# Column sums of K's and Q's squares in several places instead of one, in a hybrid DeltaNet layer

### What does this kernel compute?

```python
def l2_normalize(x):
    return x * lax.rsqrt(jnp.sum(x * x, axis=-1, keepdims=True) + RMS_EPS)

def dn_prepare(qkv, b, a, conv_w, a_log, dt_bias):
    qkv = jax.nn.silu(dwconv_centred(qkv, conv_w)).astype(jnp.float32)
    q, k, v = jnp.split(qkv, 3, axis=-1)
    q = l2_normalize(q.reshape(bsz, length, DN_HEADS, DN_HEAD_DIM)) * (DN_HEAD_DIM ** -0.5)
    k = l2_normalize(k.reshape(bsz, length, DN_HEADS, DN_HEAD_DIM))
    ...
    g = -jnp.exp(a_log) * jax.nn.softplus(a + dt_bias)

def gated_delta_chunked(q, k, v, g, beta, s0):
    gc = jnp.cumsum(to_chunks(g), axis=-1)
    ...
    def step(s, xs):
        u_i, w_i, qg_i, qk_i, kd_i, gl_i = xs
        v_new = u_i - jnp.einsum('bhcd,bhde->bhce', w_i, s)
        o_i = jnp.einsum('bhcd,bhde->bhce', qg_i, s) + jnp.einsum('bhij,bhje->bhie', qk_i, v_new)
        s = s * gl_i[..., None, None] + jnp.einsum('bhcd,bhce->bhde', kd_i, v_new)
        return s, o_i
    s_fin, o = lax.scan(step, s0, (u, w, qg, qk, kd, g_last))
```

### Which lines change?

Q's sums of a head, eight matmuls in slot 2 of step 2, go in pairs to slots (1, 1), (1, 2), (2, 0) and (2, 2), each ahead of the slot's projections. K's ten sums of the next head, ahead of the projections of slot 1 of step 4, go in groups of 4, 3 and 3 behind the projections of slots (4, 1), (4, 2) and (5, 0). The square root, the reciprocal, the spreads and the norms of K come one step later, the last norm behind the last step. In the prologue the decay sums and K's sums, which stood in a row, are taken chunk by chunk, each chunk followed by five of V's products.

```diff
-    def tensor(pe):
-        pe.wait_ge(v, 8 + (SERIES - 1) + 5)
-        for c in range(NCH):
...
-        mm.then_inc(sums, 1)
+    def tensor(pe, c):
+        if c == 0:
+            pe.wait_ge(v, 8 + (SERIES - 1) + 5)
...
+        if c == NCH - 1:
+            mm.then_inc(sums, 1)
...
-Q_SUM_STEP, K_SUM_STEP, SPREAD_STEP = 2, 4, 6
+Q_SUM_STEP, K_SUM_STEP, SPREAD_STEP = 2, 4, 7
+Q_SUM_AT = {(1, 1): (0, 2), (1, 2): (2, 4), (2, 0): (4, 6), (2, 2): (6, 8)}
+K_SUM_AT = {(4, 1): (0, 4), (4, 2): (4, 7), (5, 0): (7, 10)}
...
-    room[Q_SUM_STEP][2] = room[K_SUM_STEP][1] = 0
+    room[K_SUM_STEP][2] = 0.35
...
-        def pe_sum(pe, hn, tile):
-
-            if tile == T_Q:
+        def pe_sum(pe, hn, tile, c0, c1):
+
+            if c0 == 0 and tile == T_Q:
                 sqd.wait(pe, hn * 2 + 2)
                 yac.wait(pe, hn * STEPS + STEPS)
-            else:
+            elif c0 == 0:
                 sqd.wait(pe, hn * 2 + 1)
                 qsd.wait(pe, hn)
-            for c in range(XCH if tile == T_Q else NCH):
+            for c in range(c0, c1):
...
-            mm.then_inc(ssd.sem, 1)
+            if c1 == (XCH if tile == T_Q else NCH):
+                mm.then_inc(ssd.sem, 1)
...
+                if (s, slot) in Q_SUM_AT:
+                    pe_sum(pe, h, T_Q, *Q_SUM_AT[s, slot])
                 if fill:
-                    if slot == 2 and s == Q_SUM_STEP:
-                        pe_sum(pe, h, T_Q)
-                    if slot == 1 and s == K_SUM_STEP:
-                        pe_sum(pe, h + 1, T_K)
                     pe_fill(pe, h + 1, *CHAIN_FILL[SLOTS * s + slot])
+                    if (s, slot) in K_SUM_AT:
+                        pe_sum(pe, h + 1, T_K, *K_SUM_AT[s, slot])
...
-                d_tensor(pe)
-                pe_sum(pe, 0, T_K)
-                pe_fill(pe, 0, TILE_END[T_Q] * GROUP_MM, PROJ_MM)
+                at = TILE_END[T_Q] * GROUP_MM
+                for c in range(NCH):
+                    d_tensor(pe, c)
+                    pe_sum(pe, 0, T_K, c, c + 1)
+                    pe_fill(pe, 0, at, at + 5)
+                    at += 5
+                pe_fill(pe, 0, at, PROJ_MM)
...
-            if s == K_SUM_STEP:
+            if s == K_SUM_STEP + 1:
                 act_std(act, hn)
...
-                    if s == K_SUM_STEP + 1:
+                    if s == K_SUM_STEP + 2:
                         dve_root(dve, h + 1)
...
+            if fill:
+                dve_norm(dve, h + 1, 2)
             outputs(NCH - 1)
```

More of the change, by code:

```diff
@@ L1159, in scalar_last @@
         act.activation(ex[:, :, :, :], ps[:, :, :, :], ACT.Exp).then_inc(s, 1)
-    def tensor(pe):
-        pe.wait_ge(v, 8 + (SERIES - 1) + 5)
-        for c in range(NCH):
[L1164 to L1168, removed]
-        mm.then_inc(sums, 1)
+    def tensor(pe, c):
+        if c == 0:
+            pe.wait_ge(v, 8 + (SERIES - 1) + 5)
+        for di, (incl, rest) in enumerate(((C_GE, C_LT), (C_LE, C_GT))):
+            h = slice(di * HEADS, (di + 1) * HEADS)
+            pe.matmul(ps[:, c, 0, h], mats[:, incl, :], g[:, c, h], start=True, stop=True)
+            pe.matmul(ps[:, c, 1, h], mats[:, rest, :], g[:, c, h], start=True, stop=True)
+        mm = pe.matmul(ps[:, c, 2, :], mats[:, C_ONE, :], g[:, c, :], start=True, stop=True)
+        if c == NCH - 1:
+            mm.then_inc(sums, 1)
     return vector_first, vector_last, scalar_first, scalar_last, tensor
@@ L1633, in between @@
                     pe_late_gates(pe, at, at + LATE_FILL[slot])
-                elif s == Q_SUM_STEP:
-                    pe_sum(pe, h, T_Q)
             yfd.wait(pe, h * 5 + 5)
```

### Where does the old version spend its time?

The page is one execution under the profiler, slowest core; times in us unless marked ns, Lnnn a source line. Parts: engine busy times, 40 slices in busy tenths (PEclk is TensorE's granted clock), DMA queues, the critical chain, the costliest instruction groups (busy, mean ns, idle before and its releaser), DMA issues. The chain is left out here.

```text
span 2610.9 us, 40271 instructions
## 1 busy us (share of the span) xinstructions
PE 2506.2 (96%) x16246; PEld 2088.1 (80%) x16246; DVE 1394.9 (53%) x2110; ACT 811.6 (31%) x1745; POOL 860.3 (33%) x580
## 2 busy tenths in 40 slices
PE   6999999999999999999999989999899999998999
PEld 4768887888888888888888877887688888886887
DVE  6783665214456556565656563256855555555342
ACT  4222554100354453645455463101211111112000
POOL 1443762333324132332313131335333333332121
PEclk9999999999899999999999999999999999998999
DMA  7231322222000010100001011323411111113442
GB/s 270 74 81 53 122 110 90 97 73 81 17 18 33 10 34 9 42 23 20 25 18 34 1 42 73 97 93 121 153 55 49 49 49 49 49 36 102 140 130 90
DMA packets 52646, 177.01 MB, mean 68 GB/s; under 512 B 5360, under 2 KB 14960, under 8 KB 51184
## 3 DMA queue, kind: packets, MB, share of 16 engines
q1 hardware_dynamic: 50160, 170.24, 20.1%
q10 hardware_dynamic: 2304, 4.20, 0.4%
HBM read 148.20 MB, written 20.97 MB: 65 GB/s over the span
## 5 line engine op out<-in xcount | busy, mean ns | idle before, releaser
L201 PE MATMUL late_ps<-h_hi,late_w_hi 128*128 128x512 f32 x784 | 307.0, 392 | 6.4 <-ACTq L127 3.7
L203 PE MATMUL late_ps<-h_hi,late_w_lo 128*128 128x512 f32 x784 | 306.3, 391 | 0.0
L202 PE MATMUL late_ps<-h_lo,late_w_hi 128*128 128x512 f32 x784 | 306.2, 391 | 0.0
L1399 PE MATMUL late_ps<-h_lo,dn_w_hi 128*128 128x512 f32 (+1 forms) x640 | 250.3, 391 | 0.0
L1399 PE MATMUL late_ps<-h_hi,dn_w_lo 128*128 128x512 f32 (+1 forms) x640 | 248.3, 388 | 0.0
L1399 PE MATMUL late_ps<-h_hi,dn_w_hi 128*128 128x512 f32 (+1 forms) x640 | 246.5, 385 | 0.7 <-ACT conv_in L1719 0.7
L184 POOL CAST late_w_hi<-late_w_raw 128x1024 fp32r<-128x1024 f32 x76 | 79.5, 1046 | 507.2 <-issue 377.7
L191 POOL TENSOR_TENSOR late_w_lo<-late_w_raw,late_w_hi 128x1024 fp32r<-128x1024 f32 x76 | 203.9, 2683 | 6.1
L2448 DVE SCALAR_TENSOR_TENSOR ffn_u<-ffn_pad,vectors,ffn_u 128x1024 f32<-128x1024 f32 x88 | 194.4, 2210 | 3.1
L201 PEld LDWEIGHTS late_ps<-h_hi,late_w_hi 128*128 128x128 f32 x784 | 147.8, 189 | 38.1 <-issue 7.2
L202 PEld LDWEIGHTS late_ps<-h_lo,late_w_hi 128*128 128x128 f32 x784 | 148.0, 189 | 31.0 <-issue 0.2
(11 more groups left out here) (360 smaller groups left out, 6033.7 us busy)
## 6 DMA issues: line engine op xcount, KB each, us to landing
late_w_raw<-in_w_up SPq DMA_DIRECT2D x44, 512.0 KB, 3.5
down_w_raw<-in_w_down SPq DMA_DIRECT2D x32, 704.0 KB, 4.4
late_w_ada<-in_w_ada SPq DMA_DIRECT2D x8, 2048.0 KB, 8.2
dn_w_raw<-in_w_dn SPq DMA_DIRECT2D x32, 512.0 KB, 3.9
w_ada<-in_w_ada SPq DMA_DIRECT2D x8, 1024.0 KB, 11.2
at_w_raw<-in_w_mg_at SPq DMA_DIRECT2D x16, 512.0 KB, 3.9
late_w_raw<-in_w_mg_dn SPq DMA_DIRECT2D x16, 512.0 KB, 3.8
late_w_raw<-in_w_out SPq DMA_DIRECT2D x16, 512.0 KB, 3.8
```

Of the source, the lines that this page charges most:

```text
L201: pe.matmul(out, self.hi[j][:, k, :], xh, start=(k == 0), stop=False)
L202: pe.matmul(out, self.hi[j][:, k, :], xl, start=False, stop=False)
L203: mm = pe.matmul(out, self.lo[j][:, k, :], xh, start=False, stop=(k == self.kt - 1))
L1399: mm = pe.matmul(bank[at_bank(s)][:, 0:n], wt[:, k, :], x[:, k, t0:t0 + n], start=(rest == 0), stop=(rest == GROUP_MM - 1))
```

### How long did it take before?

| what | value |
|---|---|
| time, median of 3 runs (lowest to highest) | 2612.45 us (2610.36 to 2613.62) |
| the profiled execution: its own time, its span | 2612.78 us, 2610.9 us |
| TensorE busy (matmul) | 2506.2 us, 96% |
| TensorE weight loads busy | 2088.1 us, 80% |
| VectorE, ScalarE, GpSimd busy | 1394.9, 811.6, 860.3 us |
| mean granted TensorE clock, share of full | 0.985 |

### What happened to the run time?

Slower: a run takes 0.65% more time than it did.

The kernel became slower: 2627.74 us (median of 5 runs, 2626.8 to 2635.5) against 2613.62 us (5 runs too, the three from before the change among them), a ratio of 1.0065 (95% interval 1.0049 to 1.0081): 14.1 us between the medians, some 17 us by the ratio. The profiled execution after has a span of 2625.2 us against 2610.9 us.

The account below looks back on a forecast made before the run. TensorE's own time was taken to bound both the chain of a head and the prologue. From 2612.5 us, 7.5 us won in the chain and 0.5 us lost in the prologue gave 2605.5 us, range 2600 to 2613 us.

Parts of the forecast that it names:

- 7.5 us won in the chain: Chain of a head: spreading K's ten sums behind projections should seldom lower the clock, winning 7.5 of 8.5 us.
- 0.5 us lost in the prologue: Prologue ahead of the first head: full clock's return against TensorE's wait and low clock, near zero, 0.5 us lost.
- The wait: Prologue, first of K's sums: TensorE, in order, waits 7.8 us for K's squares, ready only at 656.5 us.
- after the wait I expect some 2 us at the low clock: Prologue, behind TensorE's wait for K's squares: the clock stays low for only some 2 us.
- the 10 us that a full clock would have given back: Prologue, at half clock from 652 to 672 us before: at full clock some 10 us would come back.
- the strongest way to end slower: Prologue: sums mixed with V's products keep the clock low through ten blocks, some 15 us more, 2618 us; slower had 0.10.
- the mix would run at full clock otherwise: Prologue: apart from some 2 us after the wait, blocks of sums and V's products were counted at full clock.
- the price of the later norms: Head's end: K's last norm, ahead of the last outputs, delays the output norm by about 1 us, within slack.
- slack of the output norm: Head's end: the output norm has 2 us of slack, enough to take the delay of about 1 us.

### Why was the prediction wrong?

The prediction added up 7.5 us won in the chain and 0.5 us lost in the prologue, 2605.5 us; the kernel became some 17 us slower instead. The main cause of the measured loss is the prologue: its first column sum now makes TensorE wait, and the blocks behind the wait ran at half clock to their end. With the old prologue put back alone the kernel took the time of before, ratio 0.9995 (0.9984 to 1.0007), instead of 1.0065 (1.0049 to 1.0081). In the trace the prologue grew by 20.1 us, 7.7 us of it a wait and some 12.9 us half clock.

**The wait was right.** The prediction put 7.8 us there, because the first of K's sums moved ahead of K's squares in an engine that works in order; 7.74 us were measured.

**The step that failed is "after the wait I expect some 2 us at the low clock".** No row stood behind the 2 us. The term took the fall for something that a few products undo, as behind K's ten sums in the chain before the change, where the clock came back within 4 us. In the prologue each block has twelve short passes (0.112 us each at full clock, whether of 1, 8 or 16 columns) and then five products, and with the wait ahead of them the granted clock stayed at 1.2 GHz for 46.5 us, from 656.9 to 703.4 us: through all ten blocks and into V's narrower products without sums between them. So the 10 us that a full clock would have given back did not come, and more was lost. With 20 products in a row behind the same wait, the clock came back after ten of them. The prediction had named a low clock through all ten blocks as the strongest way to end slower, at 2618 us, but gave slower only 0.10; it also took 15 us for it and kept the gain of the chain at 7.5 us. Its sums are loose here: 2605.5 us and 15 us are 2620.5 us, and 10 us back less 7.8 us of wait and 1 us for 2 us at half clock would be 1.2 us won, not 0.5 us lost.

**That the mix would run at full clock otherwise was half right.** With K's sums four blocks later, so that the wait was gone, the blocks held the full clock for 18 us, the last 8.7 us of them with all twelve passes, and then lost it. With the wait and 20 products behind it, such blocks held it for 11.1 us and lost it. So in none of the three traces with this mix did it hold the clock to its end, and behind the wait it did not lift it; why it falls without a wait is open. The times of these two kernels spread over 18 and 16 us, the fast ones with the higher mean clock (0.991 and 0.984 at the ends of one, 0.988 and 0.983 at those of the other); those of the kernel before spread over 12 us. Without the wait the kernel took 2608.49 us, ratio 0.9985 (0.9969 to 1.0001). As far as that run shows, which also put lighter blocks at both ends, the wait is what turned the prologue's change into a loss: it costs its own 7.7 us and starts the blocks at the low clock.

**The chain's gain of 7.5 us was mis-sized.** The mechanism was right: before, the clock fell behind K's ten sums in five of seven heads, 1.65 us each, 8.2 us; in the four traces with the changed chain it is 1.00 at all 28 places of K's sums. But in the trace with the old prologue a period from one head's output to the next takes 115.65 us, where one that kept its clock took 115.03 us before; 0.37 us of these 0.62 us is a new wait of TensorE in step 8 for VectorE's outputs, which now come behind K's first norm and V's first tap. From the first head's output to the eighth's that trace leaves 3.8 us of gain, and the measured time shows 1.3 us (4.2 us gained to 1.8 us lost). The prediction looked for the price of the later norms at the head's end, where it counted on slack of the output norm, and not in step 8.

The Trainium skill, page "TensorE: Matmul & The Clock Gate", section "Why this matters for your kernels", warns that an idle gap of TensorE between bursts sends it back to the half clock. The trace agrees: the sum behind the idle 7.74 us ran at 0.50. The same section of the Trainium skill says that keeping TensorE busy gets the full clock back, and here the trace differs: between 672 and 701 us TensorE is busy for 29.00 of 29.00 us by the records, and the granted clock is 0.50.

### What carries over to other kernels?

Before putting short matmuls among long ones, look up for each of them when its operands are ready: in an engine that works in order, the first one moved ahead of its data stops all that stand behind it. Where the clock has fallen, put a run of long matmuls first and the mixed work behind it, and don't count on a mix to lift it. And when a fall of the clock is removed, price what the new order costs each step on the other engines, too; here, by the trace, it was more than half of the gain (3.7 us of 6.6 us over the six periods).

### What did the runs show of the hardware?

The granted clock of a stretch depends on what went before it, not only on its instructions: blocks of twelve short passes and five products ran at 1.00 for 11.1 us when 20 products stood ahead of them, and at 0.50 for 44 us when a wait did. Nor does a TensorE that the records show as busy keep its clock: in the kernel before, the decay sums ran in a row without a gap from 647.65 us at 1.00, and from 652 us the granted clock was 0.50.

The same program gets a different mean clock in different executions: 0.984 to 0.991 over ten executions with K's sums four blocks later, 18 us apart, where the old prologue with the changed chain had 0.986 to 0.988 over ten, 9 us apart, and the kernel before 0.982 to 0.986 over 25, 12 us apart. That it is the mix of the prologue where those executions differ was not seen, since only one of each kernel was traced.
